# Turning a memory head's probabilities with VectorE blocks and GpSimd copies instead of identity products

**Profiler page.** The page is one execution under the profiler, slowest core; times in us unless marked ns, Lnnn a source line. Parts: engine busy times, 40 slices in busy tenths (PEclk is TensorE's granted clock), DMA queues, the critical chain, the costliest instruction groups (busy, mean ns, idle before and its releaser), DMA issues.

```text
span 2658.0 us, 42549 instructions
## 1 busy us (share of the span) xinstructions
PE 2644.6 (99%) x14576; PEld 2284.3 (86%) x14576; DVE 1898.7 (71%) x2953; ACT 1393.5 (52%) x2106; POOL 159.9 (6%) x274
## 2 busy tenths in 40 slices
PE   9999999999999999999999999999999999999998
PEld 8888888888888888888888888888888888888887
DVE  6766778888778777776777656666787575675675
ACT  5555467775556555565545545555554344443443
POOL 4000000000000111000000000000046000000000
PEclk9999999999999999999999999999999999999999
DMA  8655565555673545665555555555556656556553
GB/s 294 196 188 189 191 221 181 180 191 185 189 251 128 176 144 162 203 206 190 179 191 177 184 187 185 172 181 175 196 184 207 197 185 192 195 185 199 190 185 132
DMA packets 120301, 501.20 MB, mean 189 GB/s; under 512 B 9328, under 2 KB 9712, under 8 KB 82704
## 3 DMA queue, kind: packets, MB, share of 16 engines
q1 hardware_dynamic: 115312, 479.76, 54.1%
q0 software_dynamic: 3744, 17.94, 2.0%
q10 hardware_dynamic: 1152, 2.31, 0.2%
HBM read 492.58 MB, written 7.38 MB: 188 GB/s over the span
## 4 chain that ended last, share of the span: by engine, by line
PE 97%; DVE 1%; ACT 1%; DVEq 0%; issue 0%; DMA 0%; ACTq 0%; SPq 0%
PE pj L1958 44%; PE pj L1964 22%; PE pj L1988 7%; PE pj L1992 7%; PE pj L1991 7%; PE mx L1958 1%; PE pj L2445 1%; PE mx L1964 1%; PE mx L2006 1%; PE mx L2403 1%; PE pj L2147 0%; PE mx L2332 0%; PE pj L2448 0%; PE mx L2333 0%; DVE w_lo L1029 0%; PE mx L2421 0%
## 5 line engine op out<-in xcount | busy, mean ns | idle before, releaser
L1029 DVE TENSOR_TENSOR w_lo<-raw,w_hi 128x1024 fp32r<-128x1024 f32 (+1 forms) x1008 | 1131.4, 1129 | 473.0 <-ACT w_hi L556 458.9
L556 ACT ACTIVATE w_hi<-raw 128x1024 fp32r<-128x1024 f32 (+1 forms) x1010 | 981.8, 977 | 712.9 <-PE pj L1958 326.1
L1958 PE MATMUL pj<-hs,w_hi 128*128 128x512 f32 x3648 | 1156.7, 398 | 0.1
L1964 PEld LDWEIGHTS pj<-hs,w_lo 128*128 128x128 f32 x3648 | 685.3, 188 | 161.2
L1964 PE MATMUL pj<-hs,w_lo 128*128 128x256 f32 x3648 | 717.1, 278 | 0.0
L1958 PEld LDWEIGHTS pj<-hs,w_hi 128*128 128x128 f32 x3648 | 558.9, 189 | 4.3 <-issue 2.1
L1958 PE MATMUL pj<-ys,w_hi 128*128 128x512 f32 x1200 | 377.3, 396 | 0.3 <-DVE w_lo L1102 0.3
L563 ACT ACTIVATE half<-pj 128x256 f32<-128x256 f32 x355 | 134.7, 380 | 336.7 <-PE pj L1964 317.1
L1964 PEld LDWEIGHTS pj<-ys,w_lo 128*128 128x128 f32 x1200 | 225.4, 188 | 53.2
L1964 PE MATMUL pj<-ys,w_lo 128*128 128x256 f32 x1200 | 235.9, 278 | 0.0
L1988 PE MATMUL pj<-w_hi,ys 128*128 128x512 f32 x560 | 218.4, 390 | 0.0
(11 more groups left out here) (383 smaller groups left out, 2341.0 us busy)
## 6 DMA issues: line engine op xcount, KB each, us to landing
raw<-in_w_up SPq DMA_DIRECT2D x64, 1024.0 KB, 4.8
raw<-in_w_down SPq DMA_DIRECT2D x64, 1024.0 KB, 5.7
raw<-in_w_ssd SPq DMA_DIRECT2D x48, 1024.0 KB, 4.8
raw<-in_w_ret_a SPq DMA_DIRECT2D x48, 1024.0 KB, 4.9
raw<-in_w_ret_b SPq DMA_DIRECT2D x48, 1024.0 KB, 4.8
raw<-in_w_out SPq DMA_DIRECT2D x64, 640.0 KB, 3.9
raw<-in_w_gate SPq DMA_DIRECT2D x32, 1024.0 KB, 4.8
raw<-in_w_mla SPq DMA_DIRECT2D x32, 512.0 KB, 3.5
```

The costliest lines, as they stand in the source:

```text
L556: A(hi, w, ACT.Copy).then_inc(hi_ready, 1)
L1029: TT(lo, w, hi.bitcast(F32), ALU.subtract).then_inc(split_ready, 1)
L1958: ins = mm(bank, w_hi[:, s + g, u], moving[t], start=opens and t == 0, stop=False)
L1964: ins = mm(bank[:, 0:T], w_lo[:, s + g, u], moving[t][:, 0], start=False, stop=closes and t == order[-1])
```

**Timings so far.**

| | before |
|---|---|
| time, median of 3 runs | 2659.49 us (2659.3 to 2659.99) |
| profiled execution, its time | 2659.66 us |
| profiled execution, its span | 2658.0 us |
| TensorE (PE) busy | 2644.6 us (99%) |
| VectorE (DVE) busy | 1898.7 us (71%) |
| ScalarE (ACT) busy | 1393.5 us (52%) |
| GpSimd (POOL) busy | 159.9 us (6%) |
| VectorE busy in 359 to 371 us | 10.55 of 12.00 us (88%) |
| VectorE busy in 1980 to 2000 us | 17.77 of 20.00 us (89%) |
| share of the chain that ended last | PE 97%, DVE 1%, ACT 1% |

**Task.**

```python
def memory_attention(q, mem_n, w_mk, w_mv):
    b_, l_, _ = q.shape
    qh = q.reshape(b_, l_, MEM_HEADS, MEM_HEAD_DIM)
    k = (mem_n @ w_mk).reshape(b_, -1, MEM_HEADS, MEM_HEAD_DIM)
    v = (mem_n @ w_mv).reshape(b_, -1, MEM_HEADS, MEM_HEAD_DIM)
    s = jnp.einsum('bqhd,bkhd->bhqk', qh, k).astype(jnp.float32) * (MEM_HEAD_DIM ** -0.5)
    p = jax.nn.softmax(s, axis=-1).astype(v.dtype)
    o = jnp.einsum('bhqk,bkhd->bqhd', p, v)
    return o.reshape(b_, l_, MEM_WIDTH)

def even_layer(x, mem_n, norm_w, w_in, ...):
    h = rms_norm(x, norm_w)
    proj = h @ w_in
    ...
    y_b = ssd_chunked(xs, dt, a, bm, cm) + xs * ssd_d.astype(jnp.float32)[:, None]
    ...
    y_m = memory_attention(mq, mem_n, w_mk, w_mv) * jax.nn.silu(mz)
    return x + jnp.concatenate([y_a, y_b, y_m], axis=-1) @ w_out
```

**Change tried.** VectorE's transposition turns every 32x32 block of the scaled probabilities in place. GpSimd then moves the blocks to their places with 32 copies of 32 partitions by 64 values. The four identity products and ScalarE's copy are gone; the value products wait for GpSimd's count in place of ScalarE's. The heads of the second layer keep the identity products.

```diff
@@ gpsimd
+            def mem_turned(i):
+
+                src = probs_s.rearrange("p (q k m y) -> p m k q y", q=2, k=2, m=4)
+                dst = pt_s.rearrange("p (k q a y) -> p a k q y", k=2, q=2, a=4)
+                pool.wait_ge(S["mem_scaled_probs"], i + 1)
+                for a in range(4):
+                    for m in range(4):
+                        for k in range(2):
+                            copy(dst[32 * m:32 * m + 32, a, k], src[32 * a:32 * a + 32, m, k])
+                pool.drain().then_inc(S["mem_pt_copied"], 1)
...
             eq_load(0)
+            mem_turned(0)
             for i in range(1, GROUPS):
...
                 eq_load(i)
+                mem_turned(i)
@@ scalar, ssd_body
-                        act.wait_ge(S["mem_pt"], M(0, 1))
-                        A(pt_s, mx[:, 4], ACT.Copy).then_inc(S["mem_pt_copied"], 1)
@@ vector, softmax_scale
+                    if blocks:
+                        dve.drain()
+                        ins = v.transpose(probs[u], probs[u])
                     ins.then_inc(S["mem_scaled_probs"], 1)
...
-                        softmax_scale(M, 1, [probs_s])
+                        softmax_scale(M, 1, [probs_s], blocks=True)
@@ tensor, ssd_body
-                def turned():
-                    pe.wait_ge(S["mem_scaled_probs"], M(0, 1))
-                    mem_pt(probs_s, 4)
-
                 def values_():
                     pe.wait_ge(S["mem_pt_copied"], M(0, 1))
                     mem_pv(vh_s, pt_s, 3)
 
-                inside = {2: {4: scores}, 5: {6: cb, 10: turned}, 7: {2: values_}, 10: {9: yoff}, 11: {15: stat}}
+                inside = {2: {4: scores}, 5: {6: cb}, 7: {2: values_}, 10: {9: yoff}, 11: {15: stat}}
```

More of the change, by code:

```diff
@@ L846, in mem_turned @@
             def mem_turned(i):
-                M = Count(4, 2, i)
                 for u in range(2):
-                    act.wait_ge(S["mem_pt"], M(u, 1))
+                    act.wait_ge(S["mem_pt"], Count(0, 2, i)(u, 1))
                     A(pt_m[:, 512 * u:512 * u + 512], mx[:, turned_in[i][u]], ACT.Copy).then_inc(S["mem_pt_copied"], 1)
@@ L1332, in softmax_shift, with softmax_scale @@
                        ALU.mult).then_inc(S["mem_shift"], 1)
-            def softmax_scale(M, heads, probs):
+            def softmax_scale(M, heads, probs, blocks=False):
                 for u in range(heads):
```

**After the run.** Slower: a run takes 1.4% more time than it did.

| | before | after |
|---|---|---|
| time, median | 2659.56 us | 2695.39 us (2694.88 to 2696.03) |
| ratio to before | | 1.0135, 95% interval 1.0123 to 1.0147 |
| span of the profiled execution | 2658.0 us | 2694.4 us |
| TensorE busy | 2644.6 us | 2652.1 us |
| VectorE busy | 1898.7 us | 1904.1 us |

The account below looks back on a forecast made before the run. The prediction took TensorE to bound the kernel throughout, busy 99% of the span. Four stands of 3 us lose 12 us and removed identity products regain 1.7, about 10 us slower: 2669 us, range 2657 to 2687.

Parts of the forecast that it names:

- the wait it named: TensorE at the value products, once in each of four groups: stands still until GpSimd's copies end, 3 us each, 12 us lost.
- The detours: TensorE, four identity products in each of four state-space groups: removing them gives back 0.43 us a group, 1.7 us in all.
- The transposition on VectorE: VectorE turning 128x512 scaled probabilities before GpSimd's copies: an estimated 0.62 us, hidden because VectorE waits for ScalarE there.
- The chain of copies: 32 GpSimd copies before the value products: 0.35 to 0.5 us each beside VectorE, 11 to 16 us against 9.7 us available.
- The other side: GpSimd copies stay at 0.3 us or below, blocks ready in time: 1.7 us saved, 2657.8 us; chance within 0.2%: 0.30.

**Why the prediction was wrong.**

The prediction was slower, by 10 us, to 2669 us in a range of 2657 to 2687; measured were 35.8 us, to 2695.39 us. Its direction and the wait it named held. The step that failed is the price of that wait: it put 3 us for each of four stands of TensorE and nothing for the clock behind them. The stands were 7.0 to 7.4 us each, and the slower clock cost 8.3 us more.

**Main cause.** The turned blocks now come from 32 GpSimd copies, which in the first group end 6.6 us after TensorE has reached the value products; TensorE runs in order and stands for 28.9 us in four groups. Behind each stand its products run at a granted clock of 0.50, for 3.3 to 6.1 us, which costs 8.3 us more. With the value products moved 26 pieces later and every copy kept, the kernel took 2657.24 us, 2.2 us under the kernel before. So the wait and what follows from it cost 35.8 + 2.2 = 38.0 us.

**The detours, 1.7 us.** The prediction let the four identity products cost TensorE 0.43 us a group. The value products of successive groups start 75.02 to 75.03 us apart in the kernel before, and 74.56 to 74.58 us apart in the two kernels without a stand, the one with later value products and the one with fills instead of copies. That is 0.46 us a group or 1.8 us in four, so this step held. Both kernels came out 2.2 us below the kernel before; both intervals reach 1.0001, that is, no change, and where the last 0.4 us come from is not shown.

**The transposition on VectorE.** The estimate was 0.62 us, hidden. It took 0.71 us, and with the value products moved, TensorE waits for nothing new. This step held.

**The chain of copies: 11 to 16 us, with 3 us of stand put into the sum.** This is the first term that was mis-sized. The chain took 15.87 to 16.13 us, the upper end of the range named. By the prediction's own numbers, 11 to 16 us against the 9.7 us at hand make 1.3 to 6.3 us of lateness, not 1.5 to 6.5; the 3 us taken stand for a chain of 12.7 us, less than the middle. The estimate also let half the values shorten the wait beside VectorE, which does not depend on the copy's size: a copy of 32x64 that meets VectorE's subtraction of 128x1024 values, both inputs in SBUF, ends about when the subtraction ends, after 1.14 to 1.30 us, and copies of 32x128 that met it took 1.18 to 1.28 us. Six of the first group's 32 copies met one, for 7.5 us, where six undisturbed ones take 0.23 us each; fourteen more were held for less, beside shorter VectorE instructions with two SBUF inputs, for 6.0 us together. The sum would have been nearer by counting those instructions of VectorE in the stretch, the long and the short, than by a mean per copy. The kernel before had shown it: its 32x128 copies have a median of 291 ns but a longest of 1349 ns, and this longest one stood beside the same subtraction.

That a copy's reading from SBUF is what waits is the explanation that fits all the runs, though a fill differs from a copy by more than the reading: fills of the same places, which read nothing, took 0.144 us each, none over 0.150 us, in the middle of the same subtractions, and the kernel took 2657.19 us. With 16 copies of twice the width in place of 32, the chain took 10.14 us in the first group, and the kernel 2662.80 us. The Trainium skill's page "SBUF — State Buffer", section "Who interferes with whom", states this: "A DVE instruction with two SBUF inputs contends with a GpSimd instruction that reads SBUF, not with one that only writes it". The trace agrees, with 1.30 us against 0.144 us. The same section says that a VectorE instruction with at most one SBUF input, outside its two-port modes, does not contend with GpSimd; the trace agrees here too, with 0.228 us for a copy beside an addition that has one input in PSUM. VectorE itself lost nothing that the profile shows: its long subtractions average 1129 ns before and after, and those that met a copy took 1.18 to 1.23 us, like their neighbours.

**The handover, not in the sum.** From the end of the last copy to the first value product 0.94 us pass in the first group (376.92 to 377.86) and 0.60 us in the others. Nearly all of it is GpSimd's drain: TensorE starts 0.05 us after the drain's end. The prediction had put the products right behind the copies. With it the first group adds up: 360.79 + 16.13 + 0.94 = 377.86, against 370.3 without the wait.

**The clock, not in the sum.** The prediction counted a stand as lost time alone. In the changed kernel the clock granted to TensorE fell during the stand, and its mean was 0.53 in the 4.25 us behind it, where TensorE did 13 products. With 28 products of no use put into the stand, so that TensorE hardly stood, the clock stayed at 1.00, 22 products went through in 4.22 us, and the kernel took 2687.12 us instead of 2695.39. That is 8.3 us for the clock, at the same arrival of the blocks, and it is what carried the time out of the range: with the same delay at full clock the 2687.12 us lie just at the range's upper end of 2687.

Together, 28.9 us of waits and 8.3 us of clock are 37.2 of the 38.0 us. The small rest is about what a wait costs beyond its length at full clock. Without a wait the value products start 0.23 us after the last pair of panel products; a wait is counted only from that pair's end, 0.39 us after its start. And the panel's second pair starts 1.66 us after the first value product behind a wait, against 1.57 us without one. Both together are 0.25 us a group, or an estimated 1.0 us in four.

**The other side.** The strongest way to no change was a chain of at most 0.3 us a copy. Undisturbed copies start 0.18 and 0.27 us apart in turn, so 32 would take an estimated 7.2 us and, with the handover, would have been ready at about 369, more than 1 us before TensorE comes to them at 370.3. VectorE's instructions decided it.

**What to carry to other kernels.**

Before work is given to GpSimd in a stretch where VectorE works from SBUF to SBUF, count VectorE's instructions with two SBUF inputs there, the long ones first: each of the long ones held one reading GpSimd instruction to its end, so fewer and wider instructions lost less than many small ones (a chain of 10.14 us with 16 copies against 16.13 us with 32). Give such a chain its time by placing the consumer late in an engine's fixed order; the same 32 copies cost 35.8 us or nothing, by the place of one wait. And where TensorE sets the time, price a stand of several microseconds above its length: here 7.2 us on average cost over 2 us more by the clock.

**What the runs showed of the hardware that was not expected.**

- GpSimd's copy and fill of the same 32x64 values differ more by what VectorE does than by themselves: 0.227 us and 0.141 us at the shortest, 1.309 us and 0.150 us at the longest.
- After a wait of 7.38 us the mean granted clock was 0.53 for the next 4.25 us. After waits of 0.68 to 1.03 us, with useless products before them, it was 1.00.
- The hand from GpSimd's last copy to TensorE took 0.94 us in the first group and 0.60 us in the other three. Why the first is longer is not shown.
- The four identity products take 0.27 us each, yet cost 0.46 us a group: they start so close that the panel product behind them begins 0.35 us after the first of them (361.89 to 362.24).
